# Token sums of squares as the stationary operand, a float32 list product and two weaker waits in a two-block transformer kernel

## The diff under test

The two sums over features no longer take the weights of the sums as stationary operand and 512 tokens as moving one: now each 128x128 block of squares is stationary and two columns (ones, and `final_g` squared) move, so that tokens come out on partitions and no transposes are needed. Mean, EPS and the combination of both norms move to five small operations of VectorE, and the root is taken of 128x8 values. The list product and its one-hot operands are plain float32. SyncE starts the weight loads for the second tile after the first gather instead of the second, and no longer waits for the last rows to come back ahead of slabs 3 and 4 of block two. On ScalarE the copy and store of the last tile but one go ahead of the rounding of the last tile's g.

```diff
@@ -239,7 +239,7 @@
 
 def units_after_moe():
     u = [(("y_tr", j), "dve") for j in range(4)]
-    u += [(("n3",), "act"), (("nt",), "dve"), (("n4",), "dve"), (("nx",), "dve")]
+    u += [(("n3", 0), "dve"), (("n3", 1), "dve"), (("n4",), "dve"), (("nx",), "dve")]
     u += [(("q", 0), "act"), (("q", 1), "act"), (("kv",), "act"), (("u", 0), "act"), (("v_tr",), "act"), (("u", 1), "act")]
     u += [(("za", 0), "act"), (("za", 1), "act"), (("zs", 0), "act"), (("zs", 1), "act")]
     n = PAIRS * QT
@@ -278,7 +278,7 @@
         PS = ctx.enter_context(nc.psum_tensor("PS", [P, 2 * PSLOTS, 512], F32))
 
         xT = sb("xT", [P, KD, T])
-        gsq, gain4, nst = sb("gsq", [P, KD]), sb("gain4", [P, KD]), sb("nst", [P, 2, QT])
+        gsq, gain4, nst = sb("gsq", [P, KD, 2]), sb("gain4", [P, KD]), sb("nst", [P, 2, QT])
         hT = sb("hT", [P, KD, TC])
         ring = sb("ring", [P, RING, SLAB])
         vec = sb("vec", [P, NVEC])
@@ -389,7 +389,6 @@
         rt_logit, rt_const, rt_rstd = region(28011, [QT, EXPERTS]), region(28075, [EXPERTS]), region(28091, [QT])
         sq_2 = region(R_HY, [KD, T])
         shift_hi_lo, root_hi_lo, eps_t = region(5120, [D]), region(22096, [T]), region(28095, [1])
-        gsq_32, root_rows, eps_n = post[:, 0].rearrange("p (k c) -> p k c", k=KD), rstd[:, 0:T], stat[:, 0, 0:1]
         hot_tile, hot_slot = region(14848, [PICKS * QT, LIST]), region(15872, [PICKS * QT, P])
         h_rows = region(0, [QT, D])
         moe_y = region(0, [QT, D])
@@ -844,7 +843,7 @@
                 sp.wait_ge(s_moe_lo[2], 2 * j)
                 sp.dma_start(ring[:, 2], moe_d[bass.ds(3 * e + 2, 1)].rearrange("a p c -> p (a c)")).then_inc(s_moe_w[2], 16)
 
-            sp.wait_ge(s_taken, 32)
+            sp.wait_ge(s_taken, 16)
             e_1 = expert_of(1)
             sp.dma_start(ring[:, 0], moe_d[bass.ds(3 * e_1, 1)].rearrange("a p c -> p (a c)")).then_inc(s_moe_w[0], 16)
             sp.dma_start(ring[:, 2], moe_d[2]).then_inc(s_moe_w[2], 16)
@@ -864,7 +863,6 @@
             sp.wait_ge(s_moe_lo[2], 2 * tiles)
             load(N_BEFORE_MOE + 2)
             sp.wait_ge(s_moe_y, tiles)
-            sp.wait_ge(s_back[QT - 1], 32)
             for n in range(N_BEFORE_MOE + 3, N_BEFORE_MOE + 5):
                 load(n)
             load_gate(0)
@@ -1387,8 +1385,8 @@
             for c in range(2):
                 cols = slice(2048 * c, 2048 * c + 2048)
                 nc.scalar.activation(rounded(moe_w_hi[0][:, cols]), ring[:, 0, cols], ACT.Copy).then_inc(s_moe_hi[2], 1)
+            moe_y_out(tiles - 2)
             gT_high(tiles - 1)
-            moe_y_out(tiles - 2)
             moe_y_out(tiles - 1)
 
             def in2_high(n):
@@ -1406,10 +1404,7 @@
             for k in range(KD):
                 act.wait_ge(s_x2, k + 1)
                 nc.scalar.activation(sq[:, k, 0:T], xT[:, k], ACT.Square).then_inc(s_sq, 1)
-            act.wait_ge(s_gsq, 2)
-            filled(act, ("n3",))
-            nc.scalar.activation(root_rows[0:64], bank(("n3",), 0)[0:64], ACT.Sqrt, scale=1.0 / D,
-                                 bias=eps_n[0:64]).then_inc(s_act_read, 1)
+            root(4, nst[:])
             for k in range(KD):
                 act.wait_ge(s_h2, k + 1)
                 nc.scalar.activation(rounded(h_hi[:, k]), hT[:, k, 0:T], ACT.Copy).then_inc(s_h_hi, 1)
@@ -1598,7 +1593,7 @@
             for k in range(KD):
                 act.wait_ge(s_x3, k + 1)
                 nc.scalar.activation(sq2[:, k], xT[:, k], ACT.Square).then_inc(s_sq, 1)
-            root(4, rstd[:, 0:T])
+            root(5, rstd[:, 0:T])
 
         @block.vector
         def _(dve):
@@ -2180,7 +2175,7 @@
             then(nc.vector.scalar_tensor_tensor(out=rk_slot, in0=rk_c, scalar=-float(P), in1=rank_of, op0=ALU.mult,
                                                 op1=ALU.add))
             of_picks(rk_slot, rk_where[:, 0])
-            then(one_hot(rounded(hot_slot), rk_where[:, 0], P))
+            then(one_hot(hot_slot, rk_where[:, 0], P))
 
             then(nc.vector.tensor_scalar(rk_n, count, P + 0.5, None, ALU.is_gt))
             for c in range(2, QT):
@@ -2198,7 +2193,7 @@
             of_picks(rk_tile, rk_where[:, 1])
             then(one_hot(hot_tile, rk_where[:, 1], LIST))
             hot_4 = hot_tile.rearrange("p (a t) c -> p a t c", a=PICKS)
-            nc.vector.tensor_tensor(rounded(hot_4), hot_4, token[:, None, :, None].broadcast_to([P, PICKS, QT, LIST]),
+            nc.vector.tensor_tensor(hot_4, hot_4, token[:, None, :, None].broadcast_to([P, PICKS, QT, LIST]),
                                     ALU.mult).then_inc(s_hot, 1)
 
             le = [P, OVER_MAX, EXPERTS]
@@ -2255,10 +2250,8 @@
                     dve.wait_ge(s_moe_gtr, j)
                 nc.vector.tensor_tensor(moe_g, moe_s, PS[:, 1, :], ALU.mult).then_inc(s_moe_g, 1)
 
-            then(nc.vector.tensor_tensor(gsq[:], V("final_g"), V("final_g"), ALU.mult))
-            nc.vector.tensor_scalar(gsq_32, gsq[:, :, None].broadcast_to([P, KD, 32]), EPS, None, ALU.add).then_inc(s_gsq, 1)
-            nc.vector.memset(eps_n[0:32], EPS * EPS)
-            nc.vector.memset(eps_n[32:64], EPS).then_inc(s_gsq, 1)
+            nc.vector.memset(gsq[:, :, 0:1], 1.0).then_inc(s_gsq, 1)
+            nc.vector.tensor_tensor(gsq[:, :, 1], V("final_g"), V("final_g"), ALU.mult).then_inc(s_gsq, 1)
             nc.vector.tensor_tensor(gain4[:], V("final_g"), V("norm_gain"), ALU.mult).then_inc(s_gsq, 1)
 
             moe_tile(0, 0)
@@ -2303,11 +2296,16 @@
                         dve.sem_inc(s_x2, 1)
                     else:
                         ins.then_inc(s_x2, 1)
-            key = ("nt",)
-            filled(dve, key)
-            nc.vector.reciprocal(nst[:], bank(key, 0)[:, 0:64 * QT].rearrange("p (t a c) -> p a t c", a=2, c=32)[:, :, :, 0]
-                                 ).then_inc(s_dve_read, 1)
-            read(dve, key)
+            for half in range(2):
+                key, tiles_of = ("n3", half), slice(2 * half, 2 * half + 2)
+                filled(dve, key)
+                sums = PS[:, 2 * U.slot(key):2 * U.slot(key) + 2, 0:2]
+                then(nc.vector.tensor_scalar(nst[:, 1, tiles_of], sums[:, :, 0], 1.0 / D, EPS, ALU.mult, ALU.add))
+                nc.vector.scalar_tensor_tensor(out=nst[:, 0, tiles_of], in0=nst[:, 1, tiles_of], scalar=EPS * D,
+                                               in1=sums[:, :, 1], op0=ALU.mult, op1=ALU.add).then_inc(s_dve_read, 1)
+                read(dve, key)
+            nc.vector.tensor_scalar(nst[:, 0], nst[:, 0], 1.0 / D, None, ALU.mult).then_inc(s_mean, 1)
+            inverse(4, nst[:])
             for n in range(2):
                 nc.vector.tensor_tensor(diag[:, n], ident[:, None, :].broadcast_to([P, QT, P]),
                                         nst[:, n, :, None].broadcast_to([P, QT, P]), ALU.mult).then_inc(s_diag, 1)
@@ -2584,7 +2582,7 @@
                     else:
                         ins.then_inc(s_x3, 1)
             norm(("n5",), T)
-            inverse(4, rstd[:, 0:T])
+            inverse(5, rstd[:, 0:T])
             for k in range(KD):
                 nc.vector.scalar_tensor_tensor(out=hT[:, k, 0:T], in0=xT[:, k], scalar=V("final_gain", k, k + 1),
                                                in1=rstd[:, 0:T], op0=ALU.mult, op1=ALU.mult).then_inc(s_final, 1)
@@ -2973,7 +2971,7 @@
             key = ("list",)
             start_unit(key)
             pe.wait_ge(s_hot, 1)
-            products(bank(key, 0)[:, 0:LIST], [(rounded(hot_slot[:, n]), rounded(hot_tile[:, n])) for n in range(PICKS * QT)], last=True)
+            products(bank(key, 0)[:, 0:LIST], [(hot_slot[:, n], hot_tile[:, n]) for n in range(PICKS * QT)], last=True)
             read(pe, key)
             read(pe, ("h_tr", QT - 1))
             pe.wait_ge(s_route, 1)
@@ -3073,19 +3071,16 @@
                     ins = nc.tensor.matmul(bank(key, 0), ones[:], x[:, k, 0:T], start=(k == 0), stop=(k == KD - 1))
                 ins.then_inc(s_filled, 1)
 
-            start_unit(("n3",))
-            pe.wait_ge(s_gsq, 1)
+            for half in range(2):
+                start_unit(("n3", half))
+            pe.wait_ge(s_gsq, 2)
             for k in range(KD):
                 pe.wait_ge(s_sq, 3 * KD + k + 1)
-                for n, w in enumerate((gsq_32[:, k], ones[:, 0:32])):
-                    ins = nc.tensor.matmul(bank(("n3",), 0)[32 * n:32 * n + 32, :], w, sq[:, k, 0:T], start=(k == 0), stop=(k == KD - 1))
-            ins.then_inc(s_filled, 1)
-            key = ("nt",)
-            start_unit(key)
-            read(pe, ("n3",))
-            for t in range(QT):
-                ins = nc.tensor.transpose(bank(key, 0)[:, 64 * t:64 * t + 64], root_rows[0:64, P * t:P * t + P], ident[0:64, 0:64])
-            ins.then_inc(s_filled, 1)
+                for t in range(QT):
+                    ins = nc.tensor.matmul(bank(("n3", t // 2), t % 2)[:, 0:2], sq[:, k, P * t:P * t + P], gsq[:, k],
```

(3 more changed lines are left out.)

## The computation

```python
h = rmsnorm(xl, norm2_g) * (1 + sc2) + sh2
y = moe(h, ...)                      # 16 experts (1024 -> 512 -> 1024), top 2 for each token
x = xl + g2 * y
x = x * rsqrt(mean(x*x) + EPS) * final_g          # end of block one
h = x * rsqrt(mean(x*x) + EPS) * norm_gain_2      # start of block two
proj = h @ w_in_2
```

## Where the time went without the edit

| | |
|---|---|
| time, three runs | 1416.5, 1417.1, 1419.15 us (median 1417.1) |
| profiled execution | 1419.15 us, span in the trace 1417.3 us |
| TensorE busy | 1277.3 us, 90% of the span |
| VectorE, ScalarE, GpSimd busy | 59%, 40%, 9% |
| chain that ended last | TensorE 76%, VectorE 10%, DMA 5%, ScalarE 4%, issue 4% |
| mean granted TensorE clock | 0.943 |
| DMA | 270.67 MB, mean 191 GB/s; about 400 to 409 GB/s in the expert loop |

### Profiler output for the unedited kernel

One profiled execution on the slowest core, in us unless ns is written; L12 is line 12 of the kernel. 1 busy time (PEld: TensorE's weight loads), 2 busy tenths in 40 slices (PEclk: granted clock), 3 DMA queues, 4 the chain that ended last, 5 costly groups with the idle time before them and its releaser, 6 DMA issues.

```text
span 1417.3 us, 16891 instructions
## 1 busy us (share of the span) xinstructions
PE 1277.3 (90%) x6442; PEld 912.5 (64%) x6442; DVE 834.1 (59%) x1238; ACT 572.5 (40%) x752; POOL 131.8 (9%) x126
## 2 busy tenths in 40 slices
PE   5999999988899899689999999579979898989796
PEld 2454456676768644478888888348867777766674
DVE  2347968736866305478888888464227555624544
ACT  1413000213544423267777777333324333324322
POOL 1100101000015000121112212110000000000000
PEclk7889999999999999799999999879999999889898
DMA  9623737566040030489999999731342454543201
GB/s 366 248 84 113 266 137 308 197 134 130 1 171 20 1 119 20 191 355 402 407 408 409 405 404 405 306 135 60 113 165 80 151 166 146 161 165 142 89 0 60
DMA packets 52838, 270.67 MB, mean 191 GB/s; under 512 B 15047, under 2 KB 22087, under 8 KB 38056
## 3 DMA queue, kind: packets, MB, share of 16 engines
q1 hardware_dynamic: 38280, 209.52, 39.8%
q0 software_dynamic: 9744, 47.19, 9.1%
q10 hardware_dynamic: 4752, 13.11, 2.3%
HBM read 229.42 MB, written 36.70 MB: 188 GB/s over the span
## 4 chain that ended last, share of the span: by engine, by line
PE 76%; DVE 10%; DMA 5%; ACT 4%; issue 4%; POOL 0%; SPq 0%; POOLq 0%; DVEq 0%; ACTq 0%
PE PS L2604 29%; PE PS L2994 6%; PE PS L2995 6%; PE PS L2996 6%; PE PS L3220 3%; PE PS L3221 3%; PE PS L3222 3%; PE PS L3126 2%; PE PS L3125 2%; PE PS L3127 2%; PE PS L3206 1%; PE PS L2867 1%; PE PS L2621 1%; PE PS L2988 1%; DMA ring<-in_slabs 1%
## 5 line engine op out<-in xcount | busy, mean ns | idle before, releaser
L2604 PE MATMUL PS<-arena 128*128 128x64 f32 (+6 forms) x770 | 188.3, 410 | 20.1 <-DMA arena<-in_small_f_w 7.7
L1311 ACT ACTIVATE arena_r<-ring 128x2048 fp32r<-128x2048 f32 x100 | 185.8, 1910 | 25.1 <-DMA ring<-in_moe 16.4
L2604 PE MATMUL PS<-hT,ring 128*128 128x512 f32 (+1 forms) x432 | 175.1, 563 | 1.4 <-ACT hT L1291 1.4
L2604 PEld LDWEIGHTS PS<-arena 128*128 128x128 f32 (+2 forms) x770 | 115.3, 197 | 84.1 <-issue 61.6
L2069 DVE TENSOR_TENSOR arena_r<-ring,arena_r 128x2048 fp32r<-128x2048 f32 x66 | 148.1, 2285 | 22.0 <-ACT arena_r L1311 21.9
L2604 PEld LDWEIGHTS PS<-hT,ring 128*128 128x128 f32 x432 | 81.1, 190 | 92.1 <-issue 86.9
L3220 PE MATMUL PS<-arena_r 128*128 128x512 f32 x256 | 107.0, 418 | 16.5 <-DVE ring_r L2465 11.6
L2994 PE MATMUL PS<-arena_r,hT_r 128*128 128x512 f32 x272 | 112.7, 414 | 7.3 <-DVE hT_r L2241 7.3
L2995 PE MATMUL PS<-arena_r,hT_r 128*128 128x512 f32 x272 | 108.9, 400 | 0.0
L3222 PE MATMUL PS<-arena_r,ring_r 128*128 128x512 f32 x256 | 103.7, 405 | 0.0
L1162 ACT ACTIVATE arena<-PS 128x1024 f32<-128x1024 f32 (+2 forms) x31 | 28.5, 925 | 177.2 <-PE PS L2604 162.4
(11 more groups left out here) (435 smaller groups left out, 2298.9 us busy)
## 6 DMA issues: line engine op xcount, KB each, us to landing
ring<-in_moe SPq DMA_DIRECT2D x51, 2048.0 KB, 10.2
ring<-in_slabs SPq DMA_DIRECT2D x27, 2048.0 KB, 10.3
ring<-in_slabs SPq DMA_DIRECT2D x9, 1024.0 KB, 5.5
y_rows<-arena ACTq DMA_DIRECT2D x17, 512.0 KB, 9.7
ssm_scratch<-arena POOLq DMA_DIRECT2D x4, 1152.0 KB, 5.8
arena<-ssm_scratch POOLq DMA_DIRECT2D x4, 1152.0 KB, 9.0
arena<-in_tab_fwd SPq DMA_DIRECT2D x2, 2048.0 KB, 15.2
ssm_scratch<-arena POOLq DMA_DIRECT2D x4, 1024.0 KB, 10.7
```

Of the source, the lines that this page charges most:

```text
L1311: nc.scalar.activation(rounded(moe_w_hi[n][:, cols]), ring[:, n, cols], ACT.Copy).then_inc(s_moe_hi[n], 1)
L2604: ins = nc.tensor.matmul(out, lhsT, rhs, start=(n == 0), stop=(n == len(pairs) - 1))
```

## Expected

One chain was taken to bound the kernel, with TensorE never waiting in the expert loop, so savings ahead of it pass through whole. Terms +1.0 - 2.4 - 0.8 + 2.3 - 0.4 = -0.3 us gave 1416.8 us, range 1413.8 to 1420.0.

## On the chip

New time over old: 1.0056, so slower.

The changed kernel takes 1428.04 us (median of 20 runs) against 1417.61 us for the kernel before, measured side by side: a ratio of 1.0056, 95% interval 1.0035 to 1.0077, which is some 8 us. (The ratio compares fast executions alone, the medians hold the slow ones too.) Forecast were 1416.8 us, and no difference. The execution in the trace has a span of 1429.6 us, 12.3 more than before; single runs of one kernel spread over 13 us and more, so the places are read from the traces.

A forecast was written before the change was run, and what follows sets the result against it.

The forecast's parts named there:

- list product: Start of the experts: 16 plain float32 records instead of 8 float32r ones, about 1.0 us more, with nothing to hide it.
- earlier loads: Start of the experts: load issued about 8 us earlier; at most 2.4 us back, as ScalarE is busy until 596.17 us.
- earlier store: End of the experts: the 9.24 us store starts about 1.2 us earlier, into the same slab traffic; 0.8 us saved.
- sums of the norm end later: Norm: 64 two-column records take 8.4 us against 7.57 and start 1.4 us later; the end moves 2.3 us later.
- shorter tail behind them: Behind the norm's sums: smaller root, no transposes, five small VectorE operations added, 1.28 us table load stays; about 0.4 us back.
- both ways to a slower kernel: Gather some 3 us late behind loads, two-column products at half clock, 2 us more: about 1421 us; slower had chance 0.18.
- The start of the sums: Norm: sums start 1.4 us later, as the second half's bank comes free only after the fourth update of xT.
- The condition that I named: Start of the experts: the 2.4 us come back only if the second gather, beside three 2 MB loads, is not late.
- The dropped wait ahead of slabs 3 and 4: End of the experts: dropping it costs nothing now, since the slabs' ring slots are released later.

## Review

### Why the prediction was wrong

The forecast was 1416.8 us, no change, as a sum of +1.0 us (list product), -2.4 (earlier loads), -0.8 (earlier store), +2.3 (sums of the norm end later) and -0.4 (shorter tail behind them). The kernel became 0.56% slower (interval 0.35 to 0.77), some 8 us. The main cause is the new norm: from the first update of the stream to the first diagonal it takes 18.03 us where the old one took 12.03, and the same 18.03 us when it is the only thing changed; with the old norm put back into the changed kernel it took 12.5 us. The forecast had 1.9 us for it. The start of the expert stage adds some 2.4 us more. The prediction had named both ways to a slower kernel, a gather some 3 us late and two-column products at half clock, but it left them out of its sum and priced half clock at 2 us more; it was 5.4 (13.80 less 8.4). The stretch that holds the whole change, from the one-hot operation ahead of the list product to the first diagonal, grew by 10.3 us; the other 2 us lie in the expert loop (282.7 before, 283.9 after, from the third tile's transposes to the last g transposes) and behind it (34.2 and 35.0 us to the first update), and they are within what the traces differ by (282.6 to 283.9, 33.8 to 35.8): a second trace of the same changed kernel has 282.6 and 34.8.

**The sums of the norm (forecast 8.4 us, measured 13.80).** This is the step that failed most. The 32 products with two moving columns are 64 records, each behind a full 128x128 float32 weight load. I priced a record at 0.131 us, the mean of 96 earlier two-column records, without asking at which clock those had run. Most had run at full clock (11 groups of eight, 0.95 to 1.05 us each, and one of 1.87). The granted clock in the norm is 0.50 throughout, the 1.2 GHz level: TensorE had done only row transposes with gaps of 0.5 to 1 us for 10 us, and had been idle for 14 us ahead of them. There a record costs 13.80 / 64 = 0.216 us. The trace of the kernel before already had that price in its timeline, at 24 us:

```profile
24.00 1.87 PE L2604 MATMUL PS<-ada_sel,post 128*128 128x2 f32 x8
```

1.87 / 8 = 0.23 us, against 8 in 0.95 us at 101.93 us. It also had what such products do to the clock, in the windows of its norm sums of block one, where 64 two-column records run from 65.37 us:

```profile
65.00:70.00 5.00, 5.00 (x45) 4.76 (x43) 0.00 (x0) 4.42 (x10) 0.00 (x0) 1.00 0.00 0
70.00:75.00 5.00, 5.00 (x25) 4.74 (x25) 0.33 (x2) 1.39 (x2) 0.00 (x0) 0.54 0.01 3
```

TensorE is busy without a pause in both rows, and the clock still falls from 1.00 to 0.54. When fillers (products whose results are overwritten) were run ahead of the norm, so that it began at full clock, its records took 0.11 us each, until the clock fell about 3 us in, and 0.21 us after; the sums took 11.27 us. So the clock, and not the form alone, made the price: 64 records at 0.11 us would be some 7 us (an estimate), no more than the old form's 7.57. The old form, begun at half clock too, ran at 0.94 over its stretch.

The Trainium skill, "TensorE: Matmul & The Clock Gate", section Part 4: PE-mode transpose, says that the full clock does not engage for transposes. The trace agrees as far as it goes: the transposes of 930 us run at 0.50 before and after, and with the fillers put among them the same stretch ran at 1.00. The two-column products did the same here: 1.00 fell to 0.54 in block one, and 0.50 stayed 0.50 for 13.80 us.

**The start of the sums and the tail.** That the second half's bank comes free only after the fourth update of the stream was right: the sums begin 3.06 us after the first update instead of 1.56, 1.5 us later against 1.4 forecast. The tail was missed in the kernel's favour: from the last product to the diagonal it takes 1.17 us after (955.11 to 956.28) and 2.90 before (940.53 to 943.43), 1.7 us less where I had 0.4. The table load is no longer behind the sums. The timeline of the changed kernel has it beside them:

```profile
945.08 1.28 ACT L1123 ACT_TABLE_LOAD   x1
```

Before, it stood at 940.60, right behind the sums, and the forecast had wrongly left it there. So the norm is +1.5 + 6.2 - 1.7 = +6.0 us.

**The list product (forecast 1.0 us more).** The count was right, 16 records for 8. The price was again that of a faster clock: 3.58 us in the changed kernel and 2.7 to 3.6 in all five traces with the float32 product, 1.0 to 1.9 in five with float32r. It sits behind 4.3 us in which TensorE waits for the one-hot operands. In the changed kernel all 16 ran at half clock; in three of the five the clock fell midway, so the 3.58 us are in part luck. The first row transposes come 2.4 us later after the one-hot operation than before, and 1.4 us later in a second trace of the same kernel (15.2 and 14.2 us against 12.8). Part of that is the first gather, which takes 5.64 and 5.50 us there and 4.62 before; why is open.

**The earlier loads (forecast 2.4 us back).** They gave nothing back; they cost. The condition that I named, that the second gather must not land late beside the three 2 MB loads, was the one that failed: it took 11.46 us instead of 4.11. TensorE's wait behind the loads shrank from 4.9 to 2.4 us, and a new wait of 3.0 us for the gather took its place; with the loads put back behind the gather it took 4.24 us again, and the third tile came no sooner. The Trainium skill, "DMA: Bandwidth & Descriptors", says that transfers started by different engines run on the same 16 DMA engines and interleave (section Issuing engines are not separate DMA queues); the two gathers of the traces, 4.11 us alone and 11.46 us beside the loads, agree. From the one-hot operation to the third tile's transposes it is 44.5 us before and 46.9 after, and 46.8 and 47.0 with only the product or only the loads put back. So the early loads beside the old product cost 2.3 us where 2.4 were to come back, the float32 product with the old loads 2.5, and both together no more than one of them: four traces with both in their old form have 44.4 to 44.7 us, six with at least one of them new 46.8 to 47.8.

**The earlier store (forecast 0.8 us).** Nothing, either way. With the copy first, TensorE idles 2.83 instead of 1.68 us and in the changed kernel runs its last products partly at half clock; with the old order the store took 10.3 us. From the last g transposes to the last copy it was 11.1 to 12.2 us in the new order and 11.0 to 12.7 in the old.

**The dropped wait ahead of slabs 3 and 4 (forecast nothing).** Not shown: no run left it out alone. The stretch up to the diagonal adds up without it; what it does behind the diagonal was not measured.

**What stays open.** The stretch that holds the change grew from 373.5 to 383.8 us, and the total by about 8. With the old norm in the changed kernel the stretch was 376.5 us and the total 0.9965 of the kernel before; with the new norm alone 380.0 us and 1.0002 (0.9965 to 1.0039). With only the list product put back it was 382.0 us and 1.0012 (0.9979 to 1.0046). These three totals are lower than their stretches, and the two measurements of the whole change, 1.0056 and 1.0062, are not; by its total alone, the new norm alone shows no loss. Runs of one kernel scatter by 13 to 27 us. From the diagonal to the end of the kernel the two traces with the old norm give 473.9 and 474.4 us and the eight with the new one 463.5 to 473.9, so it is not excluded that later stages give part of the norm's cost back. With the sums done three times the total rose by 2.19% (1.76 to 2.62), 31 us, for 33.6 us in the stretch. So most of a cost at this place reaches the time. Against the whole change on the same chip, the old norm put back was 0.97% quicker, about 14 us, give or take 6. That the norm is the largest part is shown; how many of its 6 us the total holds is beyond these runs.

### What to carry to other kernels

Price an instruction at the clock of the place where it will run: look at the granted clock there and find rows of the same shape at that clock, not a mean over both levels. A form that moves far fewer columns need not be cheaper if every product brings a full weight load: here it would have been about even at full clock, and it stayed at half clock for 13.80 us where the wide products ran at 0.94. A transfer that is started earlier can slow whatever lands at that time, here a gather from 4.11 to 11.46 us; look for the small gather beside it before counting the gain.

### What was not expected of the hardware

Two-column products with gapless 128x128 float32 weight loads did not keep the full clock: it fell about 5 us in during block one's sums and about 3 us in behind the fillers, and never rose in 13.8 us, nor in the 41.11 us of the tripled sums (192 records, 0.214 us each). The ScalarE table load of 1.28 us stood behind the sums with the old root and beside them with the new one, in every trace; what places it was not tested.
